# Four-piece projections and a reordered round on all engines in a two-layer RWKV-7 and GLA trunk on eight Trainium2 cores

### What does this kernel compute?

```python
u, gb, gc, zc, r, k, v, zw = jnp.split(h @ w_in, EVEN_SPLITS, axis=-1)
...
def _wkv7_scan(r, w, k, kk, a, v, s0):
    def step(s, inp):
        r_t, w_t, k_t, kk_t, a_t, v_t = inp
        s_kk = jnp.einsum('zbhvk,zbhk->zbhv', s, kk_t)
        s = (s * w_t[..., None, :] - s_kk[..., :, None] * (kk_t * a_t)[..., None, :]
             + v_t[..., :, None] * k_t[..., None, :])
        return s, jnp.einsum('zbhvk,zbhk->zbhv', s, r_t)
```

### Which lines change?

A projection unit was issued in two halves, each of four 128x512 products (for v: two of four token blocks). It is now issued in four pieces, each of two such products (for v: one token block), and other work of the round stands between the pieces. Where no other work stood between the halves, pe_unit issues the four pieces one after the other. The lists of all four engines within a round are given a new order; the steps themselves, their operands and their banks are the same.

```diff
-    def pe_x(pe, u, bank, half):
+    def pe_x(pe, u, bank, q):
...
-            for k in range(4 * half, 4 * half + 4):
+            for k in range(2 * q, 2 * q + 2):
                 x = HT[:, k, :].rearrange("p (b t) -> p b t", t=256)[:, nat(g), :]
                 m = mm(pe, PS[bank][:].rearrange("p (b t) -> p b t", t=256), WKS[SLAB[kind] + p][:, k, :], x, k == 0, k == 7)
-        if half:
+        if q == 3:
             m.then_inc(*pe.tick('x', *u))
+
+    def pe_unit(pe, u, bank):
+        for q in range(4):
+            pe_x(pe, u, bank, q)
@@ def pe_round
+        pe_g(pe, R + 1, 3) if B else None
         pe_z0(pe, 2 * R) if S else None
+        pe_x(pe, x1, GA, 0) if x1 else None
         pe_scb(pe, 2 * R + 7) if N else None
-        pe_g(pe, R + 1, 3) if B else None
         pe_scb(pe, 2 * R + 6) if N else None
         pe_g(pe, R + 2, 0) if A else None
+        pe_x(pe, x1, GA, 1) if x1 else None
         pe_bonus(pe, R + 3) if N else None
         pe_u(pe, 2 * R) if S else None
-        pe_x(pe, x1, GA, 0) if x1 else None
+        pe_x(pe, x1, GA, 2) if x1 else None
         pe_kk(pe, kk0, GB) if kk0 else None
-        pe_ny(pe, R + 2, 1) if A else None
-        pe_ny(pe, R + 1, 4) if B else None
+        pe_x(pe, x1, GA, 3) if x1 else None
         pe_sv(pe, 2 * R) if S else None
         pe_kk(pe, kk1, GB) if kk1 else None
         pe_oo(pe, 2 * R) if S else None
+        pe_ny(pe, R + 2, 1) if A else None
         pe_sck(pe, 2 * R + 6) if N else None
+        pe_x(pe, x2, GB, 0) if x2 else None
         pe_sck(pe, 2 * R + 7) if N else None
+        pe_z0(pe, 2 * R + 1) if S else None
+        pe_x(pe, x2, GB, 1) if x2 else None
         pe_g(pe, R + 2, 1) if A else None
-        pe_x(pe, x1, GA, 1) if x1 else None
-        pe_z0(pe, 2 * R + 1) if S else None
+        pe_x(pe, x2, GB, 2) if x2 else None
+        pe_ny(pe, R + 1, 4) if B else None
+        pe_x(pe, x2, GB, 3) if x2 else None
+        pe_bkt(pe, 2 * R + 3) if B else None
+        pe_u(pe, 2 * R + 1) if S else None
+        pe_th(pe, R + 5) if T else None
+        pe_ny(pe, R + 2, 2) if A else None
         pe_g(pe, R + 1, 4) if B else None
-        pe_x(pe, x2, GB, 0) if x2 else None
         pe_bkt(pe, 2 * R + 2) if B else None
-        pe_u(pe, 2 * R + 1) if S else None
-        pe_ny(pe, R + 2, 2) if A else None
-        pe_x(pe, x2, GB, 1) if x2 else None
-        pe_th(pe, R + 5) if T else None
+        pe_xt(pe, R - 6) if done(R, 6) else None
         pe_sv(pe, 2 * R + 1) if S else None
+        pe_g(pe, R + 2, 2) if A else None
+        pe_cs(pe, R + 5) if T else None
         pe_oo(pe, 2 * R + 1) if S else None
-        pe_g(pe, R + 2, 2) if A else None
-        pe_xt(pe, R - 6) if done(R, 6) else None
-        pe_bkt(pe, 2 * R + 3) if B else None
-        pe_cs(pe, R + 5) if T else None
-        pe_ny(pe, R + 1, 5) if B else None
-        pe_n0(pe, R + 3) if N else None
         lend(R - 2) if done(R, 2) else None
         pe_ny(pe, R + 2, 3) if A else None
+        pe_ny(pe, R + 1, 5) if B else None
         pe_ta(pe, R + 5) if T else None
+        pe_n0(pe, R + 3) if N else None
@@ def act_round, def dve_round, def pool_round: the same steps in a new order; the end of ScalarE's
         act_gn_sq(act, R - 2) if done(R, 2) else None
         act_n0(act, R + 3) if N else None
-        act_ta(act, R + 5) if T else None
```

More of the change, by code:

```diff
@@ L736, in pe_col @@
         m.then_inc(*pe.tick(*key))
-    def pe_x(pe, u, bank, half):
+    def pe_x(pe, u, bank, q):
         kind, c, g, p = u
-        if half == 0:
+        if q == 0:
             for s in ((0, 1) if kind == 'V' else (p,)):
@@ L745, in pe_x @@
         if kind == 'V':
[L746 to L751, removed]
+            t0 = 256 * (7 - g if p else g) + 64 * q
+            for k in range(8):
+                for h in range(2):
+                    m = mm(pe, PS[bank][hs(h), q * 128:(q + 1) * 128], HT[:, k, t0:t0 + 64], WKS[4 + h][:, k, :], k == 0, k == 7)
         else:
-            for k in range(4 * half, 4 * half + 4):
+            for k in range(2 * q, 2 * q + 2):
                 x = HT[:, k, :].rearrange("p (b t) -> p b t", t=256)[:, nat(g), :]
                 m = mm(pe, PS[bank][:].rearrange("p (b t) -> p b t", t=256), WKS[SLAB[kind] + p][:, k, :], x, k == 0, k == 7)
-        if half:
+        if q == 3:
             m.then_inc(*pe.tick('x', *u))
+    def pe_unit(pe, u, bank):
+        for q in range(4):
+            pe_x(pe, u, bank, q)
     def pe_kk(pe, u, bank):
@@ L764, in pe_lead @@
     def pe_lead(pe, g):
[L766 to L771, removed]
+        pe_unit(pe, ('K', 0, g, 0), CH0)
+        pe_unit(pe, ('K', 0, g, 1), CH1)
+        pe_unit(pe, ('R', 0, g, 0), GA)
         pe_kk(pe, (0, g, 0), GB)
-        pe_x(pe, ('R', 0, g, 1), CH0, 0)
-        pe_x(pe, ('R', 0, g, 1), CH0, 1)
+        pe_unit(pe, ('R', 0, g, 1), CH0)
         pe_kk(pe, (0, g, 1), CH1)
@@ L1246, in act_round @@
         kk0, kk1 = kkunits(R)
+        act_g(act, R + 1, 3) if B else None
         act_z0(act, 2 * R) if S else None
         act_kt1(act, kk0) if kk0 else None
-        act_g(act, R + 1, 3) if B else None
         act_g(act, R + 2, 0) if A else None
+        act_kt1(act, kk1) if kk1 else None
         act_uu(act, 2 * R) if S else None
-        act_kt1(act, kk1) if kk1 else None
         act_gn_rs(act, R - 4) if done(R, 4) and R % 2 == 0 else None
@@ L1256, in act_round @@
         act_norm_kk(act, kk1) if kk1 else None
-        act_g(act, R + 2, 1) if A else None
         act_z0(act, 2 * R + 1) if S else None
         act_x(act, x1, GA) if x1 else None
+        act_g(act, R + 2, 1) if A else None
+        act_x(act, x2, GB) if x2 else None
         act_uu(act, 2 * R + 1) if S else None
-        act_x(act, x2, GB) if x2 else None
         act_th(act, R + 5) if T else None
+        act_g(act, R + 1, 4) if B else None
         act_bkt(act, 2 * R + 2) if B else None
-        act_g(act, R + 1, 4) if B else None
+        act_g(act, R + 2, 2) if A else None
         act_bkt(act, 2 * R + 3) if B else None
+        act_decay(act, R + 5) if T else None
         act_ob(act, 2 * R + 1) if S and not last(R) else None
-        act_g(act, R + 2, 2) if A else None
-        act_decay(act, R + 5) if T else None
+        act_ta(act, R + 5) if T else None
         act_gn_sq(act, R - 2) if done(R, 2) else None
         act_n0(act, R + 3) if N else None
-        act_ta(act, R + 5) if T else None
     def act_wkv(act):
@@ L1465, in dve_round @@
         dve_g1(dve, R - 3) if done(R, 3) else None
-        dve_gg(dve, R + 4) if W else None
+        dve_scb(dve, 2 * R + 7) if N else None
         dve_bon(dve, R + 3) if N else None
         dve_scb(dve, 2 * R + 6) if N else None
-        dve_scb(dve, 2 * R + 7) if N else None
+        dve_gg(dve, R + 4) if W else None
         dve_kt2(dve, kk0, GB) if kk0 else None
+        dve_glw(dve, R - 5) if done(R, 5) else None
+        dve_kt2(dve, kk1, GB) if kk1 else None
+        dve_sb(dve, 2 * R + 1) if S else None
+        dve_ob(dve, 2 * R) if S and last(R) else None
         dve_ny(dve, R + 2, 1) if A else None
-        dve_sb(dve, 2 * R + 1) if S else None
+        dve_sck(dve, 2 * R + 6) if N else None
+        dve_sck(dve, 2 * R + 7) if N else None
+        dve_b1(dve, R + 4) if W else None
         dve_ny(dve, R + 1, 4) if B else None
[L1474 to L1479, removed]
         dve_ny(dve, R + 2, 2) if A else None
-        dve_glw(dve, R - 5) if done(R, 5) else None
+        dve_wy(dve, R - 6) if done(R, 6) else None
         dve_dd(dve, R) if S else None
-        dve_ob(dve, 2 * R + 1) if S and last(R) else None
-        dve_wy(dve, R - 6) if done(R, 6) else None
         dve_b2(dve, R + 4) if W else None
         dve_sb(dve, 2 * R + 2) if B else None
+        dve_gc(dve, R - 3) if done(R, 3) else None
+        dve_ny(dve, R + 2, 3) if A else None
+        dve_ob(dve, 2 * R + 1) if S and last(R) else None
         dve_xn(dve, R - 5) if done(R, 5) else None
         dve_ny(dve, R + 1, 5) if B else None
-        dve_ny(dve, R + 2, 3) if A else None
     def dve_wkv(dve):
@@ L1604, in pool_round @@
             pool_w2(pool, R // 16 + 1, 1)
+        pool_gsc(pool, R - 5) if done(R, 5) else None
+        pool_ao(pool, R + 4) if W else None
+        pool_xs(pool, R) if S else None
         pool_bv(pool, R - 5) if done(R, 5) else None
-        pool_xs(pool, R) if S else None
-        pool_gsc(pool, R - 5) if done(R, 5) else None
+        pool_ff(pool, R + 4) if W else None
+        pool_out(pool, R // 2 - 1) if R > 0 and R % 2 == 0 and R <= UNITS else None
         pool_km(pool, R + 4) if W else None
-        pool_out(pool, R // 2 - 1) if R > 0 and R % 2 == 0 and R <= UNITS else None
         pool_ro(pool, R + 4) if W else None
         pool_ko(pool, R + 4) if W else None
+        pool_slabs(pool, R)
         pool_tk(pool, R + 3) if N else None
[L1613 to L1616, removed]
         pool_kkf(pool, kk1) if kk1 else None
@@ L1619, in pool_round @@
```

(3 more changed lines are left out.)

### Where does the old version spend its time?

One profiled execution on the slowest core, in us unless ns is written; L12 is line 12 of the kernel. 1 busy time (PEld: TensorE's weight loads), 2 busy tenths in 40 slices (PEclk: granted clock), 3 DMA queues, 4 the chain that ended last, 5 costly groups with the idle time before them and its releaser, 6 DMA issues.

```text
span 1998.0 us, 77016 instructions; the slowest of 8 cores (1982.6 to 1998.0 us)
## 1 busy us (share of the span) xinstructions
PE 1672.8 (84%) x32224; PEld 1047.6 (52%) x32224; DVE 1217.2 (61%) x2152; ACT 1036.9 (52%) x1947; POOL 921.3 (46%) x1096
## 2 busy tenths in 40 slices
PE   0579999987889998899898899988887678999556
PEld 0234444434766666666566666567665333444432
DVE  0566664414556788767788666887766534334665
ACT  0532222054555687666877566876555424355552
POOL 1243333216555676656677656766563332112330
PEclk9989999996999999999999999999988689999678
DMA  9626543700010200100100102000002542101202
GB/s 250 189 58 154 127 95 64 192 8 12 9 17 9 33 9 6 30 11 20 22 7 12 29 9 33 9 6 18 11 30 72 83 115 43 22 32 27 59 22 95
DMA packets 46989, 102.30 MB, mean 51 GB/s; under 512 B 4340, under 2 KB 18036, under 8 KB 44728
## 3 DMA queue, kind: packets, MB, share of 16 engines
q1 hardware_dynamic: 29064, 66.37, 10.6%
q0 software_dynamic: 17584, 31.00, 10.5%
HBM read 107.39 MB, written 20.97 MB: 64 GB/s over the span
## 4 chain that ended last, share of the span: by engine, by line
PE 67%; issue 10%; ACT 9%; DVE 8%; DMA 3%; POOL 2%; SPq 0%; DVEq 0%; ACTq 0%; POOLq 0%
PE ps L305 67%; DMA E<-ada 3%; DVE E L322 3%; POOL E L319 2%; ACT E L309 2%; DVE E L319 1%; ACT G L1135 1%; ACT G L1133 1%; DVE G L322 1%; ACT E L310 1%; ACT E L1950 1%; ACT L1170 0%; DVE HT L313 0%; DVE T L322 0%; DVE OB L322 0%
## 5 line engine op out<-in xcount | busy, mean ns | idle before, releaser
L305 PE MATMUL ps<-E 64*64 64x64 bf16 (+1 forms) x17532 | 509.1, 201 | 79.5 <-issue 34.6
L305 PEld LDWEIGHTS ps<-E 64*64 64x64 bf16 x17532 | 430.0, 112 | 191.8 <-issue 174.0
L309 ACT ACTIVATE E<-ps 128x512 bf16<-128x512 f32 (+2 forms) x680 | 354.5, 562 | 237.1 <-PE ps L305 236.7
L305 PE MATMUL ps<-HT,E 128*128 128x512 bf16 (+1 forms) x1312 | 290.0, 383 | 23.8 <-ACT E L309 13.0
L322 DVE SCALAR_TENSOR_TENSOR E<-E,ps 128x512 bf16<-128x512 bf16 x320 | 216.8, 684 | 143.0 <-PE ps L305 141.6
L305 PE MATMUL ps<-G,E 64*64 64x64 bf16 (+2 forms) x3516 | 221.0, 204 | 20.5 <-issue 13.8
L305 PE MATMUL ps<-HT,G 128*128 128x512 bf16 x832 | 217.1, 394 | 9.1 <-DVE OB L322 6.7
L305 PEld LDWEIGHTS ps<-HT,E 128*128 128x128 bf16 (+1 forms) x1312 | 128.9, 99 | 182.5 <-issue 33.4
L305 PEld LDWEIGHTS ps<-G,E 64*64 64x64 bf16 (+1 forms) x3516 | 168.6, 112 | 42.5 <-issue 34.9
L319 POOL TENSOR_TENSOR T<-T,G 128x512 f32<-128x512 f32 x64 | 74.5, 1163 | 234.4 <-DVE LBS L1388 105.2
L319 DVE TENSOR_TENSOR E<-ps,CB 128x512 bf16<-128x512 f32 x272 | 174.4, 682 | 10.8 <-PE ps L305 10.1
(11 more groups left out here) (191 smaller groups left out, 2899.7 us busy)
## 6 DMA issues: line engine op xcount, KB each, us to landing
E<-ada SPq DMA_DIRECT2D x48, 512.0 KB, 6.3
G<-xT SPq DMA_DIRECT2D x8, 1024.0 KB, 24.0
E<-ewt POOLq DMA_DIRECT2D x32, 256.0 KB, 10.2
x<-G SPq DMA_DIRECT2D x32, 256.0 KB, 3.1
G<-ewt POOLq DMA_DIRECT2D x32, 256.0 KB, 5.6
o_wkv<-E SPq DMA_DIRECT2D x32, 128.0 KB, 1.9
G<-x SPq DMA_DIRECT2D x4, 1024.0 KB, 8.8
E<-owin POOLq DMA_DIRECT2D x2, 2048.0 KB, 16.2
```

Source lines behind the costliest of these rows:

```text
L305: return pe.h.matmul(out, lhsT, rhs, start=start, stop=stop, **open_)
L309: return act.h.activation(out=out, in_=in_, func=ACT.Copy)
```

### What were the times without the change?

| what | value |
|---|---|
| time, median of 3 runs | 2071.14 us (2004.37 to 2097.77) |
| the profiled execution | 1999.59 us |
| its span on the slowest core | 1998.0 us |
| spans of the eight cores | 1982.6 to 1998.0 us |
| TensorE busy over the span | 1672.8 us, 84% |
| VectorE busy | 1217.2 us, 61% |
| ScalarE busy | 1036.9 us, 52% |
| GpSimd busy | 921.3 us, 46% |

### What happened to the run time?

The kernel needs nearly the same time, 0.33% more.

The changed kernel takes 2006.82 us (median of 20 runs, 2000.77 to 2072.41), the kernel before 2000.42 us (median of 20 runs beside them). The ratio of the two is 1.0033, with a 95% interval of 1.0022 to 1.0044: slower by a third of a per cent, some 7 us. In some executions, the profiled one of the changed kernel among them (0.932 on the cores 0 to 3 against 0.945 on the cores 4 to 7), the cores of one half of the chip are granted a lower clock and the time is up to some per cent longer, so the ratios leave those executions out, and all rows of the changed kernel here are of core 5, as are the rows of the kernel before that are set beside them.

The account below looks back on a forecast made before the run. The prediction took TensorE to set the time in the recurrence's rounds. From about 2004 us it took 50 us of idle time and added 35 us of tile changes, a gain of 15 us: 1990 us, range 1950 to 2058 us.

Parts of the forecast that it names:

- 35 us paid for changes: Four more projection pieces in each of 56 rounds: at most 45 us, taken as 35 us because some fill waits.
- The price of a change of the tile kind: TensorE, around a projection piece: about 0.1 us for entering the block and 0.1 us for leaving, 0.2 us a piece.
- half of the idle time goes: TensorE in the recurrence's rounds: pieces behind z0, u and the squaring steps remove 50 us of 99.5 us idle time.
- The two waits that were named: TensorE's largest idle times: 77.9 us with no releaser and 21.6 us behind ScalarE's copies, 99.5 us together.
- TensorE sets the time in all rounds: Recurrence's rounds: TensorE bounds them, busy 92.88 us of 100 at clock 1.00; no other engine passes 68.50 us.
- The way to the other side: n0 last: bank wait 0.5 us in 56 rounds, 45 us paid, 20 us idle gone; 2057 us (over 2% slower: 0.14).

### Why was the prediction wrong?

The prediction was 1990 us, a gain of 15 us from about 2004 us, by half of 99.5 us of TensorE's idle time gone (50 us) and 35 us paid for changes between 64-row tiles and full tiles. The measured ratio is 1.0033 (1.0022 to 1.0044), 7 us the other way.

**The main cause.** The change swaps waits of TensorE for changes of its tile kind and loses a little in the swap. In the 48 steady rounds the waits fell from 110.8 to 91.8 us, 19.0 us, and the changes rose from 61.0 to 87.6 us, 26.6 us (787 changes from step to step in all rounds before, 1089 after, at 0.095 us). The two parts of the change were run apart. With the new lists but the units in halves again, the kernel stood at 1.0027 of the time before; with the old lists and the units in pieces, at 1.0087; with both, at 1.0033. So neither part gains by itself, and the pieces cost 0.9 per cent in the old lists and next to nothing in the new ones. There they stand where the new lists had opened a wait: against the new lists with halves the waits are 24.2 us lower and the changes 26.8 us higher.

**The price of a change of the tile kind** was sized rightly: 0.2 us for two of them, from the four products that held the engine 0.97 us. Of the 35 us that were to be paid 29 us are there (302 more changes at 0.095 us). The forecast counted 224 more pieces, 45 us, and took off 10 us for pieces that fill waits. The count was too high instead: in the rounds without a normalisation unit kk nothing stands between the pieces 3 and 4 of the first unit, so that cut adds no change.

**The step that failed is the gain: that half of the idle time goes, 50 us.** It was a guess of a share, not read from a wait, and it put the waits that a new order opens at nothing. The two waits that were named did shrink by about as much, from 101.2 to 55.0 us on core 5 between 500 and 1550 us (the forecast spoke of them as idle time of a window of 100 us, but they are of these 1050 us). But others opened: behind VectorE's step of the inverse from 2.8 to 12.2 us, behind ScalarE's copies at another line from 0.6 to 7.3 us. By the step they hold up, most of the first lies before the third squaring step, g(R+2,2): there the wait, in the time above the products, rose from 2.9 to 17.7 us over 60 rounds, because only three short steps stand between it and the step whose result VectorE must first take in (0.69 us); before, a projection half, th and two state steps stood there. Net of these, 19.0 us of waits went, not 50.

Taking that wait out did not help. With the step ahead of it, ny(R+2,2), put one place earlier, it went (17.1 to 2.6 us), 19.4 us appeared before ny(R+2,2) itself, which waits for ScalarE, and the kernel took 1.0090 of the time before. Where ScalarE has time to spare the rounds were no longer than in the changed kernel (93.87 and 95.67 us for six of them, profiled apart). In the twelve rounds in which it is nearly full TensorE sat idle for up to 1.4 us before that step, behind about half of these waits its granted clock fell to 1.2 GHz, for 23 to 38 us in all on a core, and these rounds took 242 us against 227. Where the clock held, such a round was as long as in the changed kernel (18.6 and 18.4 us).

**The premise that failed is that TensorE sets the time in all rounds.** "No other engine passes 68.50 us" of 100 was true of the window and false of the rounds in it. In every other round of a part of each 16 (R mod 16 = 10, 12, 14, 0) ScalarE has its copies, table loads of 1.28 us and the normalisation of kk, and is busy 86 to 95 per cent of the round, 17.04 of 17.94 us in one of them. With the Ln and the Exp of that normalisation left out, and 11 table loads gone with them, the kernel before took 0.9832 of its time (0.9783 to 0.9882), more than the change was forecast to gain; of the 36.4 us by which its profiled rounds are shorter, 19.4 us lie in those twelve rounds and 11.8 us in the rounds that lead in. The full ScalarE hid part of what the change costs: those twelve rounds went from 225.3 to 226.8 us by it, and with ScalarE relieved in both kernels from 205.9 to 219.7 us. The changed kernel is then 0.8 per cent slower than the old one, not 0.3, by two executions of each. That the full ScalarE also swallowed a gain of the new lists is not shown, as no kernel with the new lists was faster with ScalarE relieved either.

**The way to the other side** was that n0, last on TensorE and ScalarE, lets the next round wait for its bank, and that 45 us of changes are paid while 20 us of idle time go, 2057 us. The wait for the bank is real in the new lists and does not show in the changed kernel, because a projection piece stands ahead of it: the idle time before the score step that takes n0's bank went from 9.3 to 2.0 us in 60 rounds, and to 20.8 us when that piece was moved behind the step. Its other half, that little idle time goes while the changes are paid, is what happened: 19.0 us went and 26.6 us were paid.

### What carries over to other kernels?

Cutting a block of full-tile products in two, to fill waits between 64-row steps, costs two changes of the tile kind, 0.2 us here; do it only at a wait that is longer than that, and put two full-tile blocks side by side where the order allows. Judge a new order by the waits that it opens as well as by those that it closes: here two rows of waits lost 46 us and all rows together 25 us. Before reordering a pipelined list, measure each kind of round by itself: an engine that is 65 per cent busy in a window of 100 us was 86 to 95 per cent busy in every other round of another stretch, and there a cost of TensorE's list did not show until that engine was relieved. A wait taken out of such a loop can come back one step up the same chain, as it did here, so follow the chain to an engine with spare time before counting the wait as gain, and look at the granted clock behind the new wait.

### What did the runs show of the hardware?

The changes between 64-row tiles and full tiles cost some 0.1 us each, whether entering or leaving, and were the same for blocks of two and of four products (0.54 and 0.97 us from start to start). In the kernel in which the step ny(R+2,2) stands one place earlier, TensorE waited 1.28 us for ScalarE in a round that had run at 2.4 GHz; 0.67 us behind the wait the granted clock fell to 1.2 GHz, for 6.83 us, and two products of 256 columns took 0.61 us there and 0.39 us at the full clock. On another core the clock held behind a wait of 1.30 us. A table load of ScalarE took 1.28 us, and the next instruction followed at once:

```profile
972.82 0.76 ACT L1128 ACTIVATE G<-G,VEC 128x512 f32<-128x512 bf16 x1
973.60 1.28 ACT L1170 ACT_TABLE_LOAD   x1
974.89 0.31 ACT L1170 ACTIVATE GST<-GST,EPS 128x16 f32<-128x16 f32 x1
```

This is the timeline of ScalarE in round 28 of the kernel before: the load starts 0.02 us after the end of the one ahead of it and is followed after 0.01 us. The Trainium skill ("ScalarE: Activation LUTs", What ACT_TABLE_LOAD costs) gives 1283 ns for the load, which the trace shows to the nanosecond, and 1380 ns of drain beside it, which does not appear in these rows; here the measurement decides. Three such loads are still 3.9 us of an 18 us round.
